# Feed-forward layer: Silu and product issued one item later, weight units in five groups instead of four

**Profiler page.** The page is one execution under the profiler, slowest core; times in us unless marked ns, Lnnn a source line. Parts: engine busy times, 40 slices in busy tenths (PEclk is TensorE's granted clock), DMA queues, the critical chain, the costliest instruction groups (busy, mean ns, idle before and its releaser), DMA issues.

```text
span 2287.9 us, 32544 instructions; the slowest of 8 cores (2262.6 to 2287.9 us)
## 1 busy us (share of the span) xinstructions
PE 1685.4 (74%) x9814; PEld 925.8 (40%) x9893; DVE 1237.2 (54%) x2387; ACT 892.3 (39%) x2005; POOL 66.9 (3%) x169
## 2 busy tenths in 40 slices
PE   4346756679999575779996568887949466888894
PEld 2224344423344232234343435544636223444563
DVE  7855472175543723775536185554562458655554
ACT  4324423245532223545522345553331245555412
POOL 2000000000000000000000000000000000000000
PEclk9677975689999898889998689999979787999997
DMA  7100211325650074227511323556214622155412
GB/s 135 28 11 11 44 38 13 100 37 94 111 101 1 1 161 103 38 34 140 96 36 65 126 39 62 102 103 41 4 38 98 160 48 39 24 100 109 20 4 78
DMA packets 55409, 148.21 MB, mean 65 GB/s; under 512 B 23611, under 2 KB 23739, under 8 KB 46825
## 3 DMA queue, kind: packets, MB, share of 16 engines
q0 software_dynamic: 16160, 93.89, 24.0%
q1 hardware_dynamic: 39081, 52.24, 10.6%
HBM read 223.47 MB, written 18.07 MB: 106 GB/s over the span
## 4 chain that ended last, share of the span: by engine, by line
PE 35%; DVE 29%; DMA 12%; issue 10%; ACT 10%; SPq 2%; DVEq 1%; ACTq 1%; POOL 0%; POOLq 0%
PE bank L898 13%; PE bank L888 5%; PE bank L883 5%; DMA gsd<-arena 4%; DVE arena L970 3%; DVE arena L720 3%; DVE arena L961 3%; ACT arena L936 3%; DMA arena<-w_gu 3%; DVE arena L722 3%; PE bank L829 2%; ACT arena L931 2%; DVE arena L740 2%; DMA arena<-xp 2%; PE bank L1063 2%
## 5 line engine op out<-in xcount | busy, mean ns | idle before, releaser
L888 PE MATMUL bank<-arena 128*128 128x344 bf16 (+2 forms) x1746 | 351.6, 344 | 73.2 <-DVE arena L974 53.7
L883 PE MATMUL bank<-arena 128*128 128x344 bf16 (+2 forms) x1746 | 359.3, 349 | 42.1 <-DMA arena<-w_gu 24.3
L898 PE MATMUL bank<-arena 128*128 128x344 bf16 (+2 forms) x1747 | 323.1, 341 | 9.0 <-issue 8.3
L888 PEld LDWEIGHTS bank<-arena 128*128 128x128 bf16 x1760 | 165.4, 99 | 248.3 <-issue 132.6
L948 ACT ACTIVATE arena<-arena 128x512 f32<-128x512 f32 (+2 forms) x220 | 120.3, 547 | 352.0 <-DVE arena L970 350.3
L883 PEld LDWEIGHTS bank<-arena 128*128 128x128 bf16 x1760 | 175.2, 100 | 191.8 <-issue 60.5
L974 DVE TENSOR_TENSOR arena<-arena,bank 128x512 bf16<-128x512 f32 (+2 forms) x220 | 128.6, 584 | 197.0 <-ACT arena L948 193.4
L772 DVE SCALAR_TENSOR_TENSOR arena<-arena,bank 128x512 f32<-128x512 f32 (+2 forms) x160 | 93.0, 581 | 262.2 <-PE bank L898 158.5
L898 PEld LDWEIGHTS bank<-arena 128*128 128x128 bf16 x1760 | 173.9, 99 | 146.6 <-issue 8.8
L694 ACT ACTIVATE arena<-arena 128x512 bf16<-128x512 f32 (+2 forms) x200 | 105.8, 540 | 260.1 <-DVE arena L772 249.1
L961 DVE SCALAR_TENSOR_TENSOR arena<-arena 128x512 f32<-128x512 f32 (+2 forms) x220 | 141.9, 645 | 95.0 <-ACT arena L936 94.7
(11 more groups left out here) (238 smaller groups left out, 1901.2 us busy)
## 6 DMA issues: line engine op xcount, KB each, us to landing
arena<-w_gu POOLq DMA_DIRECT2D x44, 1024.0 KB, 10.4
arena<-w_dn POOLq DMA_DIRECT2D x32, 704.0 KB, 15.3
arena<-gsd SPq DMA_DIRECT2D x48, 263.0 KB, 5.2
arena<-xp SPq DMA_DIRECT2D x16, 512.0 KB, 3.6
arena<-w_inc POOLq DMA_DIRECT2D x8, 1024.0 KB, 13.5
yp<-arena SPq DMA_DIRECT2D x16, 512.0 KB, 2.6
gsd<-arena SPq DMA_DIRECT2D x16, 263.5 KB, 5.6
arena<-gsd SPq DMA_DIRECT2D x16, 262.8 KB, 6.2
```

The lines of the kernel that those rows point to most:

```text
L883: ins = pe.matmul(gb[:, :n], sv[:, k, j * 128:(j + 1) * 128], XB[:, k, c0:c0 + n], start=k == 0, stop=k == 7)
L888: ins = pe.matmul(ub[:, :n], sv[:, k, 256 + j * 128:256 + (j + 1) * 128], XB[:, k, c0:c0 + n], start=k == 0, stop=k == 7)
L898: ins = pe.matmul(bk, WDN[:, m, k * 128:(k + 1) * 128], HID[:, k, c0:c0 + n], start=k == 0, stop=k == NH - 1)
```

**Starting point.**

| what | value |
|---|---|
| median of 3 runs | 2289.75 us (2288.1 to 2297.55) |
| the profiled execution | 2289.68 us, span 2287.9 us |
| spans of the 8 cores | 2262.6 to 2287.9 us |
| TensorE busy with matmuls | 1685.4 us, 74% |
| VectorE busy | 1237.2 us, 54% |
| ScalarE busy | 892.3 us, 39% |
| taps (L961, L970), mean of one | 645 and 643 ns |
| product (L974), mean of one | 584 ns |
| copy, scaled copy, Silu (L931, L936, L948), mean of one | 493, 701 and 547 ns |
| gate and up weights, 1 MB, from issue to landing (median of 44) | 10.4 us |

**Computes.**

```python
def _causal_dwconv(x, cache, w, b):          # depthwise, K_F = 3 taps, the last tap on the current row
    ...
    return y + b, xc[:, xc.shape[1] - (k - 1):]

def _conv_ffn(x, cache, w_gate, w_up, conv_w, conv_b, w_down):
    gate, new_cache = _causal_dwconv(x @ w_gate, cache, conv_w, conv_b)
    return (jax.nn.silu(gate) * (x @ w_up)) @ w_down, new_cache

for l in range(DEPTH):                       # DEPTH = 2, D_MODEL = 1024, D_FF = 2816
    ...                                      # mixer of the layer
    x = _layer_norm(ALPHA * x + mixer, ...)
    x = _layer_norm(ALPHA * x + _conv_ffn(x, ...), ...)
```

**Modification.** On both engines the loop over the items has its last step moved: in the turn of item r, ScalarE does the copies of item r and then the Silu of item r-1, and VectorE does the taps of item r and then the product of item r-1. The last Silu and the last product follow the loop. The groups of weight units, which were 3, 3, 3 and 2 units, are 3, 2, 2, 2 and 2. The first of two functions of the same name, which was never called, is left out.

```diff
-    UGROUPS = [list(range(g, min(g + 3, 11))) for g in range(0, 11, 3)]
+    UGROUPS = [[0, 1, 2], [3, 4], [5, 6], [7, 8], [9, 10]]
...
+        def silu(r):
+            hj, c0, n, ti = items[r]
+            act.wait_ge(*S.tap0[st, l, r])
+            if r >= 2:
+                h2, _, _, t2 = items[r - 2]
+                act.wait_ge(*S.hid[st, l, h2, t2])
+            act.activation(SG[r % 2][:, :n], AA[r % 2][:, :n], AF.Silu).then_inc(*S.silu(st, l, r))
+
         for r, (hj, c0, n, ti) in enumerate(items):
-            g, aa, sg = GRR[r % 3], AA[r % 2], SG[r % 2]
+            g, aa = GRR[r % 3], AA[r % 2]
...
-            act.wait_ge(*S.tap0[st, l, r])
-            if r >= 2:
-                h2, _, _, t2 = items[r - 2]
-                act.wait_ge(*S.hid[st, l, h2, t2])
-            act.activation(sg[:, :n], aa[:, :n], AF.Silu).then_inc(*S.silu(st, l, r))
+            if r >= 1:
+                silu(r - 1)
+        silu(len(items) - 1)
...
+        def product(r):
+            hj, c0, n, ti = items[r]
+            dve.wait_ge(*S.silu[st, l, r])
+            dve.wait_ge(*S.up_mm[st, l, hj, ti])
+            dve.tensor_tensor(HID[:, hj, c0:c0 + n], SG[r % 2][:, :n], bank(("u", st, l, hj, ti))[:, :n], ALU.mult
+                              ).then_inc(*S.hid(st, l, hj, ti))
...
-            dve.wait_ge(*S.silu[st, l, r])
-            dve.wait_ge(*S.up_mm[st, l, hj, ti])
-            dve.tensor_tensor(HID[:, hj, c0:c0 + n], sg[:, :n], bank(("u", st, l, hj, ti))[:, :n], ALU.mult
-                              ).then_inc(*S.hid(st, l, hj, ti))
+            if r >= 1:
+                product(r - 1)
+        product(len(items) - 1)
```

More of the change, by code:

```diff
@@ L847, in ffn_items @@
                 for hj in (un * 2, un * 2 + 1)]
[L849 to L852, removed]
     def pool_down(pool, st, l, m):
@@ L955, in dve_ffn @@
         fcw = PC[("fcw", l)]
-        for r, (hj, c0, n, ti) in enumerate(ffn_items(st)):
-            g, aa, sg = GRR[r % 3], AA[r % 2], SG[r % 2]
+        items = ffn_items(st)
+        def product(r):
[4 more added lines that the diff above has]
+                              ).then_inc(*S.hid(st, l, hj, ti))
+        for r, (hj, c0, n, ti) in enumerate(items):
+            g, aa = GRR[r % 3], AA[r % 2]
             p = prompt_cols(c0, n)
```

**Outcome.** Faster: a run takes 4.4% less time than it did.

The changed kernel took 2189.2 us (median, 2185.0 to 2192.0), a ratio of 0.9557 to the kernel before, with a 95% interval of 0.9525 to 0.9588: about 100 us came off, where 70 were forecast. The profiled execution took 2191.82 us, its span is 2190.2 us.

The account below looks back on a forecast made before the run. The prediction took the ScalarE-VectorE chain to bound stage 1: 42 us a layer less 12 for weight switches, about 30, 60 in both layers; with 10 from stage 0, about 70 us off, giving 2219 us, range 2188 to 2252.

Parts of the forecast that it names:

- The chain, not an engine, bounds stage 1, and both layers together lose 60 us.: Stage 1 feed-forward: ScalarE-VectorE chain sets 2.97 us an item, TensorE needs 2.34; about 30 us off a layer, 60 in both.
- The sum of the pace: Stage 1 feed-forward: 66 items at 2.97 us against 2.34 us, 42 us gained in each of two layers.
- Four switches instead of three cost 12 us a layer.: Stage 1 weight groups: four group switches, each late by about 3 us, cost 12 us a layer against the gain.
- the same lead of about four items: Weight unit loaded into a slot freed near a group's end: 9.4 us of lead at the new pace, loads 10.4 us.
- Stage 0 gives 5 us a layer: Stage 0 feed-forward: TensorE hardly waits for the product, mostly for weights; some 5 us off a layer, 10 in both.
- The down projection follows at once: After gate and up: the down projection starts directly, so all of the about 70 us saved is on the path.

**Why the way was right and the size was not.**

The main cause: in the kernel before, the pace of the gate and up stretch was set by a loop through two engines, Silu, copies, scaled copy, first tap, second tap, next Silu, which closed in 2.97 us at 344 columns, where TensorE needs 2.34 us, and in 3.73 us at 512 columns, where it needs 3.46 us. Issuing Silu one item later opens it: with that move and the new groups, but the product in its old place, the kernel ran at 0.962 of the time before, and with the product's move and the new groups, but Silu in its old place, at 1.001. The whole change ran at 0.9557. Its second move is worth the last 0.6 points: with Silu alone moved, a shorter loop of 2.49 us (Silu, product, two taps) remains, and moving the product opens that too, so that TensorE sets the pace.

Step by step:

- *The chain, not an engine, bounds stage 1, and both layers together lose 60 us.* Right. Core 0 shows 68.5 us. The sum of the pace, 42 us a layer, was a low one, since items with sample columns went from 3.32 to 2.39 us, 0.93 us instead of 0.63; with them it is 48 us a layer. The stretches got 34 us shorter; what took the rest is in part the weights of the next step, and was not taken apart further.
- *Four switches instead of three cost 12 us a layer.* This step failed, in its size and in the sign of the added switch. On core 0 the kernel after waits 1.2 and 5.5 us for weights in one layer of stage 1 and 1.3 and 4.6 us in the other, all at the first switch, and loses, by an estimate from the drawn lengths of the groups behind these waits, some 1.7 us more in each. I had given every load the same lead of about four items, 9.4 us, and the median of 10.4 us, which makes it 1 us late and not the 3 us that I took, and then counted switches. But loads that leave together slow each other: the three of the first switch landed after 9.8, 15.7 and 19.1 us, one by itself took 7.7 us. A ring of three slots with groups of two always has one unit loaded ahead, and sends two loads at a switch instead of three. With the new order and the old groups the kernel stood at 0.974, so the new groups are worth 1.8 points, some 40 us, once the loop is open; waits for weights on core 0 were then 51.6 us in 22 places, against 15.0 us in 5. With the old order the new groups are worth nothing: 1.000. The two halves of the change are not a sum, for the second removes what the first would have uncovered.
- *Stage 0 gives 5 us a layer, because TensorE waits only 1.7 us there for the product and 10.1 us for weights.* This step failed: it gave 12.1 and 10.9 us on core 0. I read the wait column alone, and in the first layer alone. The same loop bound stage 0: Silu followed Silu in 3.73 us, through the waits for weights and without them, and mostly in 3.45 us in the changed kernel, which is 0.28 us on each of 44 items, 12 us a layer. In layer 0 the weights kept TensorE waiting 11.5 us, which cost nothing because the loop was slower still; the forecast says this of the weight waits in stage 1 and does not ask it in stage 0. In layer 1, with 1.6 us of waits for weights, the wait for the product was there and not printed: before 31 of 44 up groups TensorE began about 0.27 us late, under the drawn end of the group before (the profile models where matmuls end). The Trainium skill, "Trainium Kernel Development and Optimization", section Performance Expectations, says that matmul busy time is a bad metric for how close a kernel is to roofline, its best possible rate, because matmuls are pipelined; the trace agrees on the pipelining, with eight matmuls drawn as 1.89 us where the next group starts 1.73 us after them.
- *The down projection follows at once* was counted as no gain. On core 0 the down projections got 6.3 us shorter in all; in the first of stage 1 the wait of 3.2 us for VectorE went to zero.

So 70 us became 100: about 8 us more in stage 1, 13 in stage 0, 6 in the down projections, as core 0 shows them; its other 2.6 us lie elsewhere. The largest error is stage 0, where the forecast saw the loop as no bound. The predicted 2219 us stands 30 us above the measured 2189.

A rival for the regular waits of TensorE for the product is a shortage of banks. The Trainium skill, "Perfetto Trace Analysis", section Optimization Strategy, reads a gap that repeats on the engine that should be saturated as a possible lack of SBUF or PSUM. Here the same eight banks stayed, and the printed waits for the product fell from 47.1 us in 77 places to 3.1 us in 2 on core 0: the banks were full because the loop was slow. No kernel with other banks was run. The clock is no rival either: its mean on core 0 was 0.876 of full speed before and 0.869 after.

The waits for weights cost more than they last. On core 0, with the new order, the old groups have 36.6 us more of weight waits than the new ones, but their gate and up stretches are 50.8 us longer. By an estimate from the timelines, 12 us of the 14 are the lower clock behind the waits: the groups of matmuls right after them are drawn 17.0 us longer in all than at full clock with the old groups, and 5.1 us longer with the new ones. What stays open is the rest of some 2 us, and what the new groups are worth with Silu alone moved, which was run with the new groups only.

**What to carry to other kernels.**

When two engines hand an item to and fro, write down the loop that leads from one operation to the same operation of the next item, with starts from the timeline, and compare it with the pace of the engine that ought to bind; move the one operation that closes the loop, and look for the next shorter loop behind it. Then ask which transfer the faster pace uncovers: a ring of slots that is used up by one group has nothing loaded for the next. And take each engine's pace from the starts of its groups over the whole stage, not from the wait column: a wait on a load that a slower loop hides costs nothing, and a short wait may not be printed.

**What the runs showed of the hardware.**

A wait for weights costs more than its length. The granted clock is the share of TensorE's full clock that a stretch had. Windows of the kernel after, core 0 (stretch, its length, busy us of each engine, granted clock of TensorE, DMA share, GB/s), just after the wait of 5.50 us and later in the same layer:

```profile
1394.90:1398.00 3.10, 3.02 (x11) 1.61 (x12) 0.00 (x0) 0.48 (x2) 0.00 (x0) 0.50 1.08 223
1410.00:1500.00 90.00, 90.00 (x614) 59.89 (x613) 63.80 (x141) 60.09 (x206) 5.80 (x11) 1.00 0.56 111
```

After 5.50 us without matmuls the granted clock was 0.50, 1.2 GHz instead of 2.4, and eight matmuls of 344 columns were drawn as 2.45 us instead of 1.33; after the wait of 1.23 us ten microseconds earlier they were 1.33 us. Once the waits are gone, the clock stays at 1.00 for the 90 us that the window covers.

Loads that are under way together slow each other. One 1 MB unit by itself took 7.7 us from issue to landing; of three issued within 9.6 us, each with a share of the down weights behind it, the first took 11.0 us, the second 14.4 and the third 17.9 us. In the first window above, with the loads of a switch under way, the DMA engines were busy all the time (share 1.08).
